# Rotary partners by copies across partition halves, ring slots by filling order, context tiles one ahead, x loaded in the order of use

## The chip, the cores and the metric

One Trainium2 chip, all eight cores. Every core runs the same program on its own share: two context requests of 256 tokens and one latent request of 1024 tokens, so 1536 tokens per core, and nothing is exchanged between cores. The metric is device time in microseconds (us) of the slowest core, for one execution of the whole four-layer network.

## The reference, cut to what matters

```python
for l in range(DEPTH):                      # DEPTH = 4, D_MODEL = 1024
    h = x * (1.0 + sc1) + sh1               # sh/sc/g = silu(cond) @ w_mod[l] + b_mod[l], 6 * 1024 columns
    q, k, v, p = split(h @ w_in[l])         # 512 | 128 | 128 | 512 columns
    q, k = axial_rope(q), axial_rope(k)     # latent tokens alone
    attn = attend(q, k, v)                  # 8 heads of 64, 2 kv heads, window 128 plus all context keys, sink
    pool = pool_mixer(p)                    # 4 groups: centred means, linear map, scale
    x = layer_norm(ALPHA * x + g1 * (concat(attn, pool) @ w_out[l]))
    h = x * (1.0 + sc2) + sh2
    x = layer_norm(ALPHA * x + g2 * conv_ffn(h))   # 1024 -> 2 * 2816, depthwise conv of 3, silu(g) * a, 2816 -> 1024

def rotate(xa, pos):                        # on dims 0..31 with the row, on 32..63 with the column
    x1, x2 = split(xa, 2)                   # two groups of 16 dims
    return xa * cos + concat([-x2, x1]) * sin
```

## The kernel before, in words

Activations are stored feature-major: `xT` (fp32) and `hT` (bf16) hold 8 chunks of 128 features by 1536 tokens. Segment P is the 512 context tokens, segment S the 1024 latent ones. Five programs, one per engine queue, are written out in a fixed order and meet at semaphores; nothing is scheduled at run time.

**Weights** come through a ring of NS = 5 SBUF slots of [128, 4096] bf16. POOL's queue issues each fill as a DMA that reads fp32 and writes bf16. `ring_order` fixes the order of the pieces: `mod` (modulation), `q`, `kv`, `p`, `out`, `up`, `dna` and `dnb` (the first 14 and the last 8 row blocks of the down weight). `fills` chooses the slot of each: that whose occupant is done earliest by `places`, a table of (layer, half, step) at which TensorE finishes with a piece. Occupants with one and the same place are a tie. The wait for the old occupant stands in POOL's own queue, so a fill that waits holds back every later fill and all POOL work behind it. In the feed-forward half one place covers many pieces: all four `dna` pieces, the `mod` piece that is used behind tile (13,'S'), and the `up` piece that ends there have the place 2*HALF-1 = 27.

**Stage A of a layer** (`stage_a` on PE, ACT and DVE) projects twelve units (`UNITS`): four q units, k and v for P; then k (unit 6 = K_S), four q units (7 to 10) and v (11) for S, each into a slot of two PSUM banks. For rotary, ACT copies an S unit's product to SBUF as fp32 in two halves (`q32`, L725), PE multiplies each by a 128x128 fp32 permutation with signs (`rotate`, L463) into another PSUM slot, and DVE forms copy * cos + product * sin in three operations per half (L953, L955, L958 or L962). `rotate` stands two units behind the projection in PE's queue.

**Stage B** (`stage_b`) runs the attention units, the pooling products (`pp`, L571, eight matmuls for each 512 tokens) and, in layer 0, eight `mod` pieces. Its first `pp` product stands behind the first two scores. Then come the output product and LayerNorm (`proj_ln`).

**Feed-forward:** `TILES` lists 22 column blocks j for P and S. In the first 14 the P tiles run three ahead of the S tiles; in the other 8 each P stands directly ahead of its own S. `down_a` (112 + 224 matmuls) runs behind tile (13,'S'), one more `mod` piece behind it, then tile (14,'P').

**Start:** POOL issues four `mod` pieces, `q`, `kv`, `p`; SP issues x (8 chunks of P, 8 of S) and the rotary tables. ACT makes `hT` of P, then of S, then the exponentials of the sinks, then the copies of the first units.

Of the kernel before, what the change touches and what calls it, by code (L numbers as in the profile page):

```python
# [6 lines left out]
F32 = mybir.dt.float32  # L7
# [18 lines left out]
TILES += [(j, sg) for j in range(HALF, 22) for sg in 'PS']  # L26
# [22 lines left out]
K_P, V_P, K_S, Q_S3, V_S = 4, 5, 6, 10, 11  # L49

# [76 lines left out]
EVENTS = ('const', 'vecs', 'constb', 'mod', 'mods', 'coef', 'coefs', 'silu0', 'h0', 'proj', 'rope', 'q32', 'roped', 'rtmp', 'qcopy', 'kvst', 'vcopy',  # L127
# [5 lines left out]
def build_once(known):  # L133
# [8 lines left out]
    rperm_d = dt("rperm", [128, 128], F32, kind="ExternalInput").ap()  # L142
# [15 lines left out]
    with ExitStack() as st:  # L158
# [8 lines left out]
        rperm = sb("rperms", [128, 128], F32)  # L167
# [33 lines left out]
        q32 = [carve(512, F32) for _ in range(2)]  # L201
        t1 = carve(512, F32)
# [14 lines left out]
        def up_before(j, sg):  # L217
            return j - 2 if j > 1 else None

# [70 lines left out]
        def _(e):  # L290
            e.dma_start(out=identb[:], in_=ident_d).then_inc(S['constb'].sem, S['constb'].did('ident', 16))
            def fills():
                full = {}
                for key in ring_order():
# [19 lines left out]
            def layer_loads(l):  # L314
# [4 lines left out]
                if l > 0:  # L319
                    e.wait_ge(S['pv'].sem, S['pv'].at((l - 1, NU - 1)))  # L320
                for kv in range(2):
                    e.dma_start(out=kz[kv][64 * kv:64 * kv + 64, 1536:1792], in_=ck[l, 64 * kv:64 * kv + 64, :]).then_inc(S['kld'].sem, S['kld'].did(l, 16))
# [59 lines left out]
        def _(e):  # L382
            e.dma_start(out=vecs[:], in_=vecs_d).then_inc(S['vecs'].sem, S['vecs'].did('all', 16))
            for sg in 'PS':
                c0, n = SEG[sg][:2]
                for c in range(8):
                    e.dma_start(out=xT[:, c, c0:c0 + n], in_=x_in[c, :, c0:c0 + n]).then_inc(x_ld[sg][c].sem, x_ld[sg][c].did(0, 16))  # L387
            for dst, src in ((rperm[:], rperm_d), (ropeC[:], ropeC_d), (ropeS[:], ropeS_d), (ecf[:], ecf_d)):
# [14 lines left out]
        def _(e):  # L403
# [44 lines left out]
            def wait_h(l, which, sg):  # L448

                if which == 0:  # L450
                    for c in range(8):
                        e.wait_ge(S['h0'].sem, S['h0'].at((sg, c)))
# [4 lines left out]
            def rotate(l, n):  # L457
                s = slot(('rope', l, n))
                if l == 0:
                    e.wait_ge(S['const'].sem, S['const'].at('all'))  # L460
                for h in range(2):
                    e.wait_ge(S['q32'].sem, S['q32'].at((l, n, h)))
                    ins = e.matmul(ps[:, 2 * s + h, :], rperm[:], q32[h], start=True, stop=True)  # L463
                ins.then_inc(S['rope'].sem, S['rope'].did((l, n)))

            def stage_a(l):
                wq, wkv = v3(weights(('q', l)), 8), ring[rings.of(('kv', l))[0]][:, 0:2048].rearrange("p (a b) -> p a b", a=8)
                for step in range(len(UNITS) + 2):
                    if 0 <= step - 2 < len(UNITS) and UNITS[step - 2][0] in 'qk' and UNITS[step - 2][2] == 'S':
                        rotate(l, step - 2)  # L470
                    if step >= len(UNITS):
                        continue
# [13 lines left out]
                    if step == K_P:  # L486
                        ctr[0] = 0
                    elif step == V_P:
                        ctr[0] = 3
                    elif step == K_S:  # L490
                        ctr[0] = 1
                    s = slot(('proj', l, step))
# [19 lines left out]
            def score(l, n):  # L512
# [3 lines left out]
                if n == 0:  # L516
                    e.wait_ge(S['kzero'].sem, S['kzero'].at(1))
                    e.wait_ge(S['qcopy'].sem, S['qcopy'].at((l, K_P)))
                if n == LAST_OF[3] + 1:
                    e.wait_ge(S['roped'].sem, S['roped'].at((l, Q_S3, 1)))  # L520
# [172 lines left out]
        def _(e):  # L693
# [4 lines left out]
            for sg in 'PS':  # L698
                c0, n, _, _, cond = SEG[sg]
                for c in range(8):  # L700
# [3 lines left out]
            e.activation(sinkx[:], vecs[:, V_SINK:V_SINK + 32], AF.Exp).then_inc(S['sinkx'].sem, S['sinkx'].did(0))  # L704
# [6 lines left out]
            def stage_a(l):  # L711
                rope_before = None
                for n, (kind, c, sg) in enumerate(UNITS):
                    if n < K_P:
                        if n > 1 or l == 0:
                            head_copy(l, n)
                        continue
                    s = bank(('proj', l, n))[0] // 2
                    t = ('proj', l, n)
                    e.wait_ge(S['proj'].sem, S['proj'].at((l, n)))  # L720
                    if kind in 'qk' and sg == 'S':
                        for h in range(2):
                            if rope_before is not None:
                                e.wait_ge(S['roped'].sem, S['roped'].at((l, rope_before, h)))
                            e.copy(q32[h], ps[:, 2 * s + h, :]).then_inc(S['q32'].sem, S['q32'].did((l, n, h)))  # L725
                        rope_before = n
                        banks.ended(t, 'q32', (l, n, 1))
                    elif kind == 'k':
# [486 lines left out]
```

## Time and profile before

| | |
|---|---|
| median of 3 runs | 2541.51 us (2539.17 to 2542.07) |
| the profiled execution: its time | 2542.99 us |
| its span, slowest core (6) | 2541.5 us |
| the other cores | 2520.9 to 2540.5 us |
| PE busy | 2160.2 us (85%) |
| DVE, ACT, POOL busy | 1503.4, 1191.5, 618.9 us |
| mean granted TensorE clock of core 6 | 0.941 |
| the chain that ended last | PE 64%, DVE 17%, issue 7%, DMA 5%, ACT 5% |

The span runs from the first to the last instruction of one core. Layers 1 to 3 repeat one pattern of some 615 us; layer 0 has the loads of the start ahead of it. What matters is where PE stood idle and what it was released by: those rows are below.

### The profile page before, as it was taken

To read this page: it belongs to the slowest core of one execution; us is meant where nothing else is said; L and a number is where in the kernel's file an instruction comes from. 1 tells how busy PE (TensorE), PEld (TensorE's weight loads), DVE (VectorE), ACT (ScalarE), POOL (GpSimd) and SP (SyncE) were. 2 spreads that over 40 slices of the span, in tenths; PEclk is the share of its full clock that TensorE was granted. 3 is DMA by queue.
4 is the path that set the end of the run, shared out by engine and by line. 5 is a ranking of instruction groups with operands and counts; after the bars stand their busy time and mean duration, and the time that the engine had idled before them with its cause. 6 is when DMAs were issued, how large, how long until landed. Compare 5 with 4: busy or idle time off the path is not lost.

```text
span 2541.5 us, 36200 instructions; the slowest of 8 cores (2520.9 to 2541.5 us)
## 1 busy us (share of the span) xinstructions
PE 2160.2 (85%) x12432; PEld 1013.8 (40%) x12432; DVE 1503.4 (59%) x2031; ACT 1191.5 (47%) x1585; POOL 618.9 (24%) x581
## 2 busy tenths in 40 slices
PE   2588899969978889988977798996997787999895
PEld 1244344434434434433433443443443443444342
DVE  0255877237657587515565768741756567872566
ACT  1355744024737665303473675520455567550347
POOL 1021154013014025302203304520310420540220
PEclk9789899989989999998999999998998999999898
DMA  9382145255220015607421111543622101220502
GB/s 186 95 134 51 34 73 96 39 99 108 52 44 13 19 28 97 104 17 133 75 46 34 18 34 34 100 75 63 120 42 46 34 18 34 36 50 7 100 1 100
DMA packets 34128, 158.30 MB, mean 62 GB/s; under 512 B 5664, under 2 KB 11040, under 8 KB 19104
## 3 DMA queue, kind: packets, MB, share of 16 engines
q0 software_dynamic: 23120, 139.50, 31.7%
q1 hardware_dynamic: 10832, 16.49, 2.0%
q8 instruction: 106, 1.74, 0.3%
q14 instruction: 70, 0.57, 0.1%
HBM read 287.08 MB, written 8.39 MB: 116 GB/s over the span
## 4 chain that ended last, share of the span: by engine, by line
PE 64%; DVE 17%; issue 7%; DMA 5%; ACT 5%; SPq 1%; DVEq 0%; POOL 0%; ACTq 0%; POOLq 0%
PE ps L442 36%; PE ps L642 10%; PE ps L625 8%; DVE xT L1035 4%; DVE xT L1037 3%; PE ps L571 3%; DMA xT<-x_in 2%; DVE xT L1024 2%; PE ps L523 2%; DMA ring<-w_up 2%; SPq L387 1%; PE ps L433 1%; PE ps L542 1%; DVE U L953 1%; PE ps L463 1%
## 5 line engine op out<-in xcount | busy, mean ns | idle before, releaser
L442 PE MATMUL ps<-hT,ring 128*128 128x512 bf16 x3168 | 721.3, 387 | 93.6 <-DVE U L1066 41.5
L849 ACT ACTIVATE U<-ps,vecs 128x512 f32<-128x512 f32 (+1 forms) x352 | 338.7, 988 | 797.7 <-PE ps L642 506.8
L442 PEld LDWEIGHTS ps<-hT,ring 128*128 128x128 bf16 x3168 | 314.4, 99 | 489.9 <-issue 134.0
L1064 DVE SCALAR_TENSOR_TENSOR U<-ps,vecs,U 128x510 f32<-128x510 f32 (+1 forms) x352 | 356.5, 1013 | 242.3 <-ACT U L849 242.2
L355 POOL TENSOR_TENSOR U<-U 128x512 bf16<-128x512 f32 (+1 forms) x176 | 319.4, 1815 | 663.0 <-ACT U L854 663.0
L625 PE MATMUL ps<-U,ring 128*128 128x512 bf16 x1536 | 376.2, 391 | 17.6 <-DVE U L1066 16.9
L1066 DVE SCALAR_TENSOR_TENSOR U<-ps,vecs,U 128x510 f32<-128x510 f32 (+1 forms) x352 | 357.5, 1016 | 37.0 <-DVE U L1064 0.5
L642 PE MATMUL ps<-hT,ring 128*128 128x512 bf16 x1408 | 326.8, 387 | 43.8 <-DMA ring<-w_up 43.8
L442 PE MATMUL ps<-U,ring 128*128 128x512 bf16 x1344 | 291.2, 379 | 0.9 <-DMA ring<-w_dna 0.9
L625 PEld LDWEIGHTS ps<-U,ring 128*128 128x128 bf16 x1536 | 153.0, 100 | 208.4 <-issue 42.8
L642 PEld LDWEIGHTS ps<-hT,ring 128*128 128x128 bf16 x1408 | 137.5, 99 | 211.1 <-issue 58.6
L1024 DVE SCALAR_TENSOR_TENSOR xT<-ps,coef,xT 128x512 f32<-128x512 f32 x192 | 142.9, 748 | 126.3 <-PE ps L625 126.3
L442 PEld LDWEIGHTS ps<-U,ring 128*128 128x128 bf16 x1344 | 131.1, 98 | 159.4 <-issue 2.3
L749 ACT ACTIVATE U<-ps 128x1024 bf16<-128x1024 f32 x184 | 181.8, 1024 | 25.0 <-PE ps L523 24.2
L1080 DVE SCALAR_TENSOR_TENSOR xT<-ps,coef,xT 128x512 f32<-128x512 f32 (+1 forms) x64 | 65.1, 1017 | 216.6 <-PE ps L442 216.6
L796 ACT CAST U<-xT 128x512 bf16<-128x512 f32 x192 | 117.6, 612 | 130.8 <-DVE xT L1024 117.8
L811 ACT ACTIVATE hT<-xT,coef 128x512 bf16<-128x512 f32 x168 | 136.0, 812 | 70.5 <-DVE xT L1037 69.0
L854 ACT ACTIVATE U<-U 128x512 f32<-128x512 f32 (+1 forms) x176 | 147.1, 836 | 28.7 <-DVE U L1066 28.7
L1035 DVE TENSOR_TENSOR xT<-xT,U 128x512 f32<-128x512 f32 x192 | 131.4, 685 | 39.0 <-ACT U L788 39.0
L1037 DVE TENSOR_TENSOR xT<-xT,U 128x512 f32<-128x512 f32 x192 | 133.0, 693 | 20.1
L304 POOL DMA_DIRECT2D ring<-w_mod x48 | 26.8, 563 | 454.8 <-PE ps L442 196.8
L363 POOL TENSOR_SCALAR xT<-xT,vecs 128x512 f32<-128x512 f32 x168 | 134.6, 808 | 0.9
(89 smaller groups left out, 1765.2 us busy)
## 6 DMA issues: line engine op xcount, KB each, us to landing
ring<-w_mod POOLq DMA_DIRECT2D x48, 1024.0 KB, 11.0
ring<-w_up POOLq DMA_DIRECT2D x44, 1024.0 KB, 9.9
ring<-w_dna POOLq DMA_DIRECT2D x16, 896.0 KB, 9.5
ring<-w_out POOLq DMA_DIRECT2D x8, 1024.0 KB, 8.7
ring<-w_dnb POOLq DMA_DIRECT2D x8, 1024.0 KB, 12.2
y<-xT SPq DMA_DIRECT2D x24, 256.0 KB, 2.0
ring<-w_q POOLq DMA_DIRECT2D x4, 1024.0 KB, 9.2
xT<-x_in SPq DMA_DIRECT2D x8, 512.0 KB, 58.4
```

The source lines that it names most:

```text
L355: e.tensor_tensor(out=mT[:, j % HALF, c0:c0 + n], in0=a_buf[:, 0:n], in1=g_buf[:, 0:n], op=ALU.mult).then_inc(S['gated'].sem, S['gated'].d ...
L442: ins = e.matmul(ps[:, 2 * s + h, :], lhs(k), rhs(k, c0 + h * 512, c0 + (h + 1) * 512), start=k == 0, stop=k == k_n - 1)
L625: ins = e.matmul(ps[:, bk, :], w[:, k, (dc % 4) * 128:(dc % 4 + 1) * 128], rhs, start=k == 0, stop=k == 7)
L642: ins = e.matmul(ps[:, bk, :], w[:, k, o + jj * 128:o + jj * 128 + 128], hT[:, k, 0:512], start=k == 0, stop=k == 7)
L749: e.activation(PT[n % 4], flat(s), AF.Exp, scale=SCALE).then_inc(S['expd'].sem, S['expd'].did((l, n)))
L849: e.activation(buf[:, 0:w], src, AF.Identity, bias=vecs[:, cbc + ch:cbc + ch + 1], scale=vecs[:, cwc + ch:cwc + ch + 1]).then_inc(S['ida'] ...
L854: e.activation(g_buf[:, 0:w], g_buf[:, 0:w], AF.Silu).then_inc(S['silu'].sem, S['silu'].did((l, j, sg)))
L1024: e.scalar_tensor_tensor(out=xv, in0=ps[:, bank(('prod',) + k)[0], :], scalar=cf(l % 2, K_G1P if which == 1 else K_G2P, cond, dc), in1=xv, ...
L1035: e.tensor_tensor(out=xv, in0=xv, in1=lnm[tb % 2], op=ALU.subtract).then_inc(S['cent'].sem, S['cent'].did(k))
L1037: e.tensor_tensor(out=xv, in0=xv, in1=lnq[tb % 2], op=ALU.mult).then_inc(S['norm'].sem, S['norm'].did(k))
L1064: e.scalar_tensor_tensor(out=tv[:, :, 1:L], in0=sv[:, :, 0:L - 1], scalar=vecs[:, c_0:c_0 + 1], in1=tv[:, :, 1:L], op0=ALU.mult, op1=ALU.a ...
L1066: e.scalar_tensor_tensor(out=tv[:, :, 0:L - 1], in0=sv[:, :, 1:L], scalar=vecs[:, c_2:c_2 + 1], in1=tv[:, :, 0:L - 1], op0=ALU.mult, op1=A ...
```

## The change

It has four edits. (1) The columns of `w_q` and of the k part of `w_kv` are permuted on the host, so that the sixteen-dim group x1 of a rotary pair lies in partitions 0 to 63 and its partner x2 at the same place in 64 to 127. ACT then copies the upper half of the PSUM product to the lower half of an SBUF buffer and the other way round (two copies of 64x1024 per unit); DVE forms product * cos + copy * (signed sin) in three operations 1024 wide. `rotate` and its fp32 matrix are gone. The two kv heads now share partitions, so the padded keys `kz` are written whole, by ACT activations that multiply with a column of zeros and ones (`kmask`). The PSUM slots of stage A are named in `SLOT_OF`. (2) Ties of ring slots go to the slot filled longest ago. (3) `TILES` has the P tiles one ahead in the second part too. (4) x is loaded by POOL's queue, P ahead of `q`, S ahead of `p`; `p` waits for S chunk 5; the rotary tables wait for `mod` piece 3; the S chunks of `hT` are split between ACT (even) and DVE (odd), behind the copies of the P units on ACT.

```diff
-TILES += [(j, sg) for j in range(HALF, 22) for sg in 'PS']
+TILES += [(HALF, 'P')]
+for j in range(HALF, 22):
+    TILES += ([(j + 1, 'P')] if j < 21 else []) + [(j, 'S')]
...
+SLOT_OF = {4: 0, 5: 3, 6: 1, 7: 2, 8: 0, 9: 3, 10: 2, 11: 1}
+ROWS_OF = [[slice(64 * half + 32 * kv, 64 * half + 32 * kv + 32) for half in range(2)] for kv in range(2)]
...
+            def load_x(sg):
+                c0, n = SEG[sg][:2]
+                for c in range(8):
+                    e.dma_start(out=xT[:, c, c0:c0 + n], in_=x_in[c, :, c0:c0 + n]).then_inc(x_ld[sg][c].sem, x_ld[sg][c].did(0, 16))
...
-                    i = len(full) if len(full) < NS else min(range(NS), key=lambda j: places.get(full[j], (0, 0, 0)))
-                    full[i] = key
+                    i = n if n < NS else min(range(NS), key=lambda j: (places.get(full[j], (0, 0, 0)), filled[j]))
+                    full[i], filled[i] = key, n
...
+                    if key == ('q', 0):
+                        load_x('P')
+                    elif key == ('p', 0):
+                        load_x('S')
+                        e.dma_start(out=identb[:], in_=ident_d).then_inc(S['constb'].sem, S['constb'].did('ident', 16))
+                        e.wait_ge(x_ld['S'][5].sem, x_ld['S'][5].at(0))
...
-            for dst, src in ((rperm[:], rperm_d), (ropeC[:], ropeC_d), (ropeS[:], ropeS_d), (ecf[:], ecf_d)):
+            e.wait_ge(r_ld[3].sem, r_ld[3].at(('mod', 0, 3)))
+            for dst, src in ((ropeC[:], ropeC_d), (ropeS[:], ropeS_d), (ecf[:], ecf_d)):
...
-                for step in range(len(UNITS) + 2):
-                    if 0 <= step - 2 < len(UNITS) and UNITS[step - 2][0] in 'qk' and UNITS[step - 2][2] == 'S':
-                        rotate(l, step - 2)
...
+                    s = SLOT_OF[step]
+                    claim(('proj', l, step), [2 * s, 2 * s + 1])
...
                     if kind in 'qk' and sg == 'S':
+                        buf = qs[(n - K_S) % 2]
+                        if n == K_S + 2:
+                            e.wait_ge(S['kmask'].sem, S['kmask'].at((l, K_S)))
+                        if n > K_S + 1:
+                            e.wait_ge(S['roped'].sem, S['roped'].at((l, n - 2)))
                         for h in range(2):
-                            if rope_before is not None:
-                                e.wait_ge(S['roped'].sem, S['roped'].at((l, rope_before, h)))
-                            e.copy(q32[h], ps[:, 2 * s + h, :]).then_inc(S['q32'].sem, S['q32'].did((l, n, h)))
+                            e.copy(buf[64 * h:64 * h + 64, 0:1024], flat(s)[64 - 64 * h:128 - 64 * h, :]).then_inc(S['shift'].sem, S['shift'].did((l, n)))
+                        if n == K_S + 1:
+                            e.wait_ge(S['roped'].sem, S['roped'].at((l, K_S)))
+                            for kv in range(2):
+                                e.activation(kz[kv][:, 512:1536], qs[0][:, 0:1024], AF.Copy, scale=kmask[:, kv:kv + 1]).then_inc(S['kmask'].sem, S['kmask'].did((l, K_S)))
...
+                e.wait_ge(S['shift'].sem, S['shift'].at((l, n)))
+                e.tensor_tensor(out=t1[:, 0:1024], in0=flat(s), in1=ropeC[:], op=ALU.mult).then_inc(S['rtmp'].sem, S['rtmp'].did((l, n, 0)))
+                banks.ended(('proj', l, n), 'rtmp', (l, n, 0))
+                e.tensor_tensor(out=buf, in0=buf, in1=ropeS[:], op=ALU.mult).then_inc(S['rtmp'].sem, S['rtmp'].did((l, n, 1)))
+                e.wait_ge(S['rtmp'].sem, S['rtmp'].at((l, n, 1)))
+                out = qT[:, c, 512:1536] if kind == 'q' else buf
+                e.tensor_tensor(out=out, in0=t1[:, 0:1024], in1=buf, op=ALU.add).then_inc(S['roped'].sem, S['roped'].did((l, n)))
```

POOL's queue at the turn between the two feed-forward parts of layer 0, with the ring's slot numbers; the wait names the work that has to end first (`down` is `down_a`, `up` and `mod` are earlier tiles and pieces). Before:

```order
L304 DMA ring3<-w_dna 128x3584 [waits mod]
L304 DMA ring4<-w_dna 128x3584 [waits up]
L355 TENSOR_TENSOR U<-U 128x1024 [waits silu] x2
L304 DMA ring0<-w_dna 128x3584 [waits mod]
L304 DMA ring0<-w_mod 128x4096 [waits down]
L304 DMA ring0<-w_up 128x4096 [waits mod]
L304 DMA ring1<-w_mod 128x4096 [waits up]
```

The same place in the changed program:

```order
L320 DMA ring4<-w_dna 128x3584 [waits up]
L320 DMA ring1<-w_dna 128x3584 [waits mod]
L374 TENSOR_TENSOR U<-U 128x1024 [waits silu] x2
L320 DMA ring0<-w_dna 128x3584 [waits up]
L320 DMA ring2<-w_mod 128x4096 [waits mod]
L320 DMA ring3<-w_up 128x4096 [waits down]
L320 DMA ring4<-w_up 128x4096 [waits down]
```

Before, the next `mod` piece went to slot 0, into which the last `dna` piece had just been put, and the next `up` piece followed it in the same slot. Now `mod` goes to slot 2, whose `mod` piece is used ahead of `down_a`, and `up` to slot 3, which holds the first `dna` piece.

PE's queue in stage A of layer 0, from k and v of P to the first pooling product (L463 is the rotary permutation, L523 and L522 are scores, L571 and L570 the pooling product). Before:

```order
L506 MATMUL ps<-ring,hT 128x256 x32
L442 MATMUL ps<-hT,ring 128x512 x32
L463 MATMUL ps<-U,rperms 128x512 x2
L442 MATMUL ps<-hT,ring 128x512 x16
L463 MATMUL ps<-U,rperms 128x512 x2
L442 MATMUL ps<-hT,ring 128x512 x16
L501 MATMUL ps<-ring,hT 128x128 x64
L523 MATMUL ps<-U,kz 128x512 x4
L571 MATMUL ps<-hT,ring 128x512 x8
```

Now:

```order
L504 MATMUL ps<-ring,hT 128x256 x32
L458 MATMUL ps<-hT,ring 128x512 x80
L499 MATMUL ps<-ring,hT 128x128 x64
L522 MATMUL ps<-U,kz 128x512 x4
L570 MATMUL ps<-hT,ring 128x512 x8
```

The five pairs of fp32 matmuls between the projections are gone, and the projections of S follow one another.

POOL's queue at the start, now (before, the x rows stood in SP's queue ahead of the rotary tables, and `w_kv` and `w_p` followed `w_q` here):

```order
L300 DMA xT<-x_in 128x512 x8
L320 DMA ring4<-w_q 128x4096
L320 DMA ring0<-w_kv 128x2048 [waits mod]
L300 DMA xT<-x_in 128x1024 [waits mod]
L300 DMA xT<-x_in 128x1024 x7
L320 DMA ring1<-w_p 128x4096 [waits x_ld_S5]
```

All x chunks have moved into the queue of the weights, P behind the four `mod` pieces and S behind `kv`.

## Rows read from the trace of the kernel before

**Rows 1.** Waits of PE: engine, line, releaser: us in total, times, longest us.

```profile
PE ps L463 <- ACT U L725: 20.5, 19, 2.0
```

**Rows 2.** Timeline, turn of layer 0: start, us, engine, line, tiles, count [idle before <-releaser].

```profile
450.17 66.64 PE L442 MATMUL ps<-U,ring 128*128 128x512 bf16 x308 [0.44 <-DMA ring<-w_dna]
451.01 0.59 POOL L304 DMA_DIRECT2D ring<-w_dna  x1
...
517.35 0.53 POOL L304 DMA_DIRECT2D ring<-w_mod  x1 [65.75 <-PE ps L442]
526.43 0.99 PE L433 MATMUL ps<-scT,ring 128*128 128x2 bf16 x32 [9.62 <-DMA ring<-w_mod]
...
539.18 6.10 PE L642 MATMUL ps<-hT,ring 128*128 128x512 bf16 x16 [11.77 <-DMA ring<-w_up]
...
552.02 3.62 PE L642 MATMUL ps<-hT,ring 128*128 128x512 bf16 x16
```

**Rows 3.** Timeline of PE, the same turn in layers 1, 2 and 3.

```profile
1141.13 0.99 PE L433 MATMUL ps<-scT,ring 128*128 128x2 bf16 x32 [9.54 <-DMA ring<-w_mod]
1152.72 6.52 PE L642 MATMUL ps<-hT,ring 128*128 128x512 bf16 x16 [10.60 <-DMA ring<-w_up]
...
1757.56 0.99 PE L433 MATMUL ps<-scT,ring 128*128 128x2 bf16 x32 [9.15 <-DMA ring<-w_mod]
1769.30 5.45 PE L642 MATMUL ps<-hT,ring 128*128 128x512 bf16 x16 [10.75 <-DMA ring<-w_up]
...
2368.26 6.33 PE L642 MATMUL ps<-hT,ring 128*128 128x512 bf16 x16 [10.66 <-DMA ring<-w_up]
```

**Rows 4.** Timeline, end of the feed-forward tiles of layer 0.

```profile
632.13 7.03 PE L625 MATMUL ps<-U,ring 128*128 128x512 bf16 x24 [4.22 <-DVE U L1066]
```

**Rows 5.** Timeline, stage A of layer 1.

```profile
713.36 9.50 PE L442 MATMUL ps<-hT,ring 128*128 128x512 bf16 x32 [9.73 <-ACT hT L811]
...
715.06 1.01 ACT L738 COPY U<-ps 128x1024 f32<-128x1024 f32 x1
...
724.41 3.62 PE L442 MATMUL ps<-hT,ring 128*128 128x512 bf16 x16
...
746.51 3.74 PE L501 MATMUL ps<-ring,hT 128*128 128x128 bf16 x64
...
758.26 2.18 PE L571 MATMUL ps<-hT,ring 128*128 128x512 bf16 x7 [4.03 <-DVE U L955]
```

**Rows 6.** Timeline, stage B of layer 1: DVE's sums, one of them beside POOL.

```profile
768.78 1.24 DVE L927 TENSOR_TENSOR U<-U 128x1039 f32<-128x1039 f32 x1
...
784.70 1.09 POOL L344 TENSOR_SCALAR_AFFINE_SELECT U<-U 128x1024 bf16<-128x1024 bf16 x1 [2.55 <-ACT U L749]
785.00 1.89 DVE L927 TENSOR_TENSOR U<-U 128x1039 f32<-128x1039 f32 x1
```

**Rows 7.** DMA queues over the first 90 us: packets, MB written, share of 16 engines.

```profile
q0 software_dynamic: 2288, 9.21, 62.3%
q1 hardware_dynamic: 3024, 8.10, 29.7%
```

**Rows 8.** Timeline of the start.

```profile
38.82 0.99 PE L433 MATMUL ps<-scT,ring 128*128 128x2 bf16 x32 [6.95 <-DMA ring<-w_mod]
...
51.70 9.24 PE L481 MATMUL ps<-hT,ring 128*128 128x512 bf16 x32 [11.88 <-ACT hT L702]
...
62.50 3.66 PE L506 MATMUL ps<-ring,hT 128*128 128x256 bf16 x32
...
82.59 2.58 ACT L702 ACTIVATE hT<-xT,coef 128x1024 bf16<-128x1024 f32 x2 [0.33 <-DMA xT<-x_in]
85.19 1.28 ACT L704 ACT_TABLE_LOAD   x1
...
87.82 9.95 PE L442 MATMUL ps<-hT,ring 128*128 128x512 bf16 x32 [21.66 <-ACT U L708]
...
131.99 3.18 PE L571 MATMUL ps<-hT,ring 128*128 128x512 bf16 x8 [3.27 <-DVE U L955]
```

More of the change, by code:

```diff
@@ L124, in end @@
         return self.ends.get(key)
[L127 removed]
+EVENTS = ('const', 'vecs', 'constb', 'mod', 'mods', 'coef', 'coefs', 'silu0', 'h0', 'h0v', 'proj', 'shift', 'kmask', 'roped', 'rtmp', 'qcopy', 'kvst', 'vcopy',
           'border', 'pp', 'p32', 'psum', 'dT', 'pmap', 'poolT', 'kvout', 'kld', 'vld', 'sinkx', 'kzero', 'vones',
@@ L200, in build_once @@
         dTt = {'P': carve(256, BF16), 'S': carve(512, BF16)}
-        q32 = [carve(512, F32) for _ in range(2)]
-        t1 = carve(512, F32)
+        qs = [sA, carve(1040, F32)]
+        t1 = sB
         PT = [carve(512, BF16) for _ in range(4)]
@@ L218, in up_before, with h0_of @@
             return j - 2 if j > 1 else None
+        def h0_of(sg, c):
+            return 'h0v' if sg == 'S' and c % 2 == 1 else 'h0'
         cur[0] = 6144
@@ L455, in wait_h @@
                     e.wait_ge(S['hA'].sem, S['hA'].at((l, which, tb, 7)))
[L457 to L464, printed above, removed]
             def stage_a(l):
                 wq, wkv = v3(weights(('q', l)), 8), ring[rings.of(('kv', l))[0]][:, 0:2048].rearrange("p (a b) -> p a b", a=8)
-                for step in range(len(UNITS) + 2):
-                    if 0 <= step - 2 < len(UNITS) and UNITS[step - 2][0] in 'qk' and UNITS[step - 2][2] == 'S':
-                        rotate(l, step - 2)
-                    if step >= len(UNITS):
-                        continue
+                for step in range(len(UNITS)):
                     kind, c, sg = UNITS[step]
@@ L717, in stage_a @@
                         continue
+                    if l == 0 and n == K_S:
+                        e.activation(sinkx[:], vecs[:, V_SINK:V_SINK + 32], AF.Exp).then_inc(S['sinkx'].sem, S['sinkx'].did(0))
+                        first_h('S', range(0, 8, 2))
                     s = bank(('proj', l, n))[0] // 2
@@ L872, in _ @@
             for kv in range(2):
-                e.memset(kz[kv][64 - 64 * kv:128 - 64 * kv, :], 0.0).then_inc(S['kzero'].sem, S['kzero'].did(kv))
+                for half in range(2):
+                    e.memset(kmask[ROWS_OF[kv][half], kv:kv + 1], 1.0)
+                    e.memset(kmask[ROWS_OF[kv][half], 1 - kv:2 - kv], 0.0)
+                e.memset(kz[kv][:, 1536:1792], 0.0).then_inc(S['kzero'].sem, S['kzero'].did(kv))
             e.wait_ge(S['vecs'].sem, S['vecs'].at('all'))
@@ L966, in stage_a @@
+                e.wait_ge(S['rtmp'].sem, S['rtmp'].at((l, n, 1)))
+                out = qT[:, c, 512:1536] if kind == 'q' else buf
+                e.tensor_tensor(out=out, in0=t1[:, 0:1024], in1=buf, op=ALU.add).then_inc(S['roped'].sem, S['roped'].did((l, n)))
+                e.wait_ge(S['roped'].sem, S['roped'].at((l, n)))
             def stage_a(l):
                 if l == 0:
+                    e.wait_ge(S['coef'].sem, S['coef'].at(('start', 0)))
+                    for c in range(1, 8, 2):
+                        e.wait_ge(x_ld['S'][c].sem, x_ld['S'][c].at(0))
+                        e.tensor_scalar(out=hT[:, c, 512:1536], in0=xT[:, c, 512:1536], scalar1=cf(0, K_A1, 1, c), scalar2=cf(0, K_B1, 1, c), op0=ALU.mult, op1=ALU.add).then_inc(S['h0v'].sem, S['h0v'].did(('S', c)))
@@ L1122, in _constants @@
     S = np.zeros((128, 1024), np.float32)
-    for p in range(128):
-        d = p % 64
-        pos = row if d < 32 else col
-        f = inv[(d % 32) % 16]
-        ang = (pos * f).astype(np.float32)
-        C[p] = np.cos(ang)
-        S[p] = np.sin(ang)
-    R = np.zeros((128, 128), np.float32)
-    for m in range(128):
-        if (m % 32) < 16:
-            R[m + 16, m] = -1.0
-        else:
-            R[m - 16, m] = 1.0
+    for r in range(128):
+        pos = row if (r % 32) < 16 else col
+        ang = (pos * inv[r % 16]).astype(np.float32)
+        C[r] = np.cos(ang)
+        S[r] = np.sin(ang) * (-1.0 if r < 64 else 1.0)
     ident = np.eye(128, dtype=np.float32)
```

99 lines of the change are left out of this document (42 added, 57 removed).

## The prediction

> **What bounds the kernel now.** Start with the table of busy times: TensorE (PE) has 85%, every other engine under 60%. So the end is set by PE and by what PE waits for, and the question for each edit is which idle stretch of PE it takes away. PE's timeline shows four kinds. The longest stands at the turn between the two feed-forward parts: in layer 0 the down product ends at 450.17 + 66.64 = 516.8, and PE then waits 9.62 us for a `mod` piece and 11.77 us for an `up` piece [rows 2]. POOL issued that `mod` fill at 517.35 because it had waited 65.75 us for the down product itself [rows 2]. The reader is to see that this is no lack of bandwidth: a fill takes some 9 us from issue to use, and it is issued 66 us late. The same turn stands in layers 1 and 2, and in layer 3 with the `up` piece alone [rows 3]. The second kind is stage A: from the start of unit K_S to the first pooling product 44.9 us pass in layer 1 [rows 5] (as many in layers 2 and 3) and 131.99 - 87.82 = 44.2 in layer 0 [rows 8], though the projections in it are worth half of that. The third is the start: K_S begins at 87.82, after 21.66 us of idleness [rows 8]. The fourth is a wait of 4.22 us ahead of the last output product of each layer [rows 4].
>
> **Ring slots by filling order.** The tie at place 27 sent the `mod` piece to slot 0, the one filled last. Now it goes to a slot whose occupant is used just ahead of the down product, so POOL issues it with the last `dna` fill, at 451 [rows 2], some 66 us before it is wanted. The `up` piece goes into the first `dna` piece's slot, free after six of the sixteen groups of the down product, about 470, so it lands before 485. Both are there at 516.8. What goes: the idle times, and the slow first 16 matmuls behind them (6.10, 6.52, 5.45 and 6.33 us where a warm set has 3.62). Layer 0: 9.62 + 11.77 + 2.48 = 23.9. Layer 1: 9.54 + 10.60 + 2.90 = 23.0. Layer 2: 9.15 + 10.75 + 1.83 = 21.7. Layer 3: 10.66 + 2.71 = 13.4 [rows 2, 3]. Sum 82.0 us. What is late next? The following fills still wait for the last `dna` piece: `mod` at 517, then `up` 9 behind it. From the two turns' rows a fill is used 9 to 10 us after its issue, a second one some 7 us later, so `up` 9 is there at about 534; it is wanted behind four P tiles (some 3.5 us each), three S tiles of twice that and three `mod` pieces, some 37 us after the turn, at 554. Twenty microseconds of cover. Lower bound of this term: one fill of 9.5 us reappears in each layer (44); upper bound 84, with nothing left.
>
> **Context tiles ahead.** This changes which tile is last but one, not which is last. The 4.22 us [rows 4] are a wait for DVE's second pass over the banks of tile (21,'S'), and the count of slots taken is unchanged, so the same tile holds the first bank that the output product wants. I take 0; if instead the wait was for the gate of (21,'P'), which now comes a tile earlier, 4 x 4.22 = 17 us would go.
>
> **Rotary by copies.** PE loses twenty fp32 matmuls per layer and its waits for the copies (20.5 us in all [rows 1]). The new queue, from K_S = 0, by rows 5: 32 matmuls cold 9.5, three sets of 16 at 3.5 (3.62 less the overlap of a row's end with the next) 10.5, v 3.6: 23.6. ACT: two copies of 64x1024 per unit; the nearest row is 1.01 us for 128x1024 from PSUM [rows 5], half the partitions being no shorter, and I take that. So the first unit, done at about 5.9 (9.5 less a warm set), is copied by 8.2. DVE: three operations of 1024; nearest 1.24 for 1039 [rows 6], with a semaphore between two of them about 3.95 per unit. Five units run from 8.4 to about 28.8. PE asks for a slot of an earlier unit three times: unit 10 wants unit 7's, free when DVE has read it (13.7; PE comes at 16.4), v wants unit 6's (9.7), the first score wants unit 8's (18.2). None holds PE. The second score wants v's own slot, copied by ACT at 24.9: about 1 us of waiting. The first pooling product begins at about 25.7, against 44.9 and 44.2 now. Gain 3 x 19.2 + 18.5 = 76.1 us. DVE is still busy with rotary for 3 us behind that point, but its next work, the first normalisation, is wanted only 5 us behind it; the S scores come later still. The two masked copies of k cost ACT 2 us between two units, where ACT waits for DVE anyway. Without that cover they would cost 8 us in four layers. Bounds: copies at half their price change nothing (DVE leads); at twice the price ACT leads and the stage ends about 10 us later per layer.
>
> One thing works against it. POOL's 24 corrections of x stand behind two fills that wait for stage A, so they now lie later relative to stage B, beside DVE. A DVE sum took 1.24 us, and 1.89 beside a POOL operation [rows 6]. I take one such surcharge and a little for its neighbour: 1 us in each of layers 1 to 3, -3 us; the far end is below, as a rival. The Trainium skill (GPSIMD Engine Reference, Specifications) says that GPSIMD's SBUF interfaces are shared with VectorE and contend with instructions that have two SBUF inputs; by that rule two of the three rotary operations are exposed, and the trace agrees, 1.89 against 1.24.
>
> **x in the order of use.** Over the first 90 us the two queues took 92% of the DMA engines, so the start is bound by bytes, and order is what can be gained. The weight queue took 0.623 x 90 = 56.1 us for 9.21 MB written, that is 6.4 us for a `mod` piece of 1.05 MB; SP's took 26.7 us for 8.10 MB, 3.3 us per MB [rows 7]. In the new order, from 3 us on: four `mod` pieces 25.6 and the vectors 1.8, so 31 (now the fourth is used at 38.82 [rows 8]); P of x (2.1 MB) 6.9, the rotary tables beside it 3.9, so 41; `q` 6.4, so 48; `kv` 3.2; S of x (4.2 MB) 13.8, so 65. PE begins with q at about 48 (now 51.70) and is through v of P after the same 14.5 us (51.70 to 62.50 + 3.66 [rows 8]), at 62.5. Then ACT: two copies of v (1.0 + 0.6), the table load and the sinks 1.5, four S chunks at 1.29 each 5.2 [rows 8], so 70.8 at the earliest; DVE's four chunks end earlier. K_S begins at about 71 instead of 87.8: gain 16.8. Bounds: if S of x lands no earlier than it does now, 3; if ACT's tail were hidden, 22. `p` and two `mod` pieces now come behind S, done at about 84, and are wanted from 97 on: cover 13 us. The Trainium skill (DMA: Bandwidth & Descriptors, Issuing engine by pattern) speaks against this edit: it gives plain loads to Sync and calls that path generally faster. With its first-byte latencies, about 1 against 0.6 us, sixteen chunks one after the other would lose 6.4 us, an estimate from that page, and the sum would be 2376; no row here shows x on POOL's queue, and rival B is the form that this objection takes in rows.
>
> **Sum.** 82.0 + 0 + 76.1 - 3 + 16.8 = 171.9 us off the profiled execution's 2543.0 gives 2371.1; that execution lies 1.5 above the median of the runs shown, so 2370. A change of 0.2% (5 us) is about what a measurement of this kernel can tell from none.
>
> **Rivals.** (A) *The wait at the turn moves on.* Freed from the first late fill, PE meets the next: `mod` and `up` 9 still wait for the last `dna` piece. For it: POOL's waits stand in one queue. Against it: 20 us of cover. One fill back per layer costs 38 us: 2408. Chance 7%. (B) *The start gives nothing.* The DMA engines are as full as before, and if x on POOL's queue is slower than 3.3 us per MB, or the tables and `q` squeeze it, K_S starts at 85: 2384. 9%. (C) *DVE becomes the bound of stage A.* With POOL beside it, each unit has two operations of 1.89 instead of 1.24: 6.5 us more for five units, so DVE ends at 35 and the first normalisation comes 4 us late; with as much again in stage B's sums, 8 us in three layers: 2394. Against it: POOL starts its corrections only when v's product is done, at about 24. 9%. (D) *The copies across halves are slow,* and the kernel ends slower. Then ACT leads, and the stage lasts 10 + 10c for a copy of c us. The other edits bring 96 us, 24 per layer, so it decides from 10 + 10c = 44.6 + 24, c = 5.9 us; at 8 us the time is about 2630. The nearest row has 1.01 us, for whole partitions, and none has a shift across halves. 2%. (E) *More than I count goes:* the 17 us at the layers' ends as well: 2353. 5%.
>
> **How the numbers follow.** The forecast, within 2358 to 2382, has 67%; A 7, B 9, C 9, D 2, E 5; 1% is left for no change within 0.2%. The range 2350 to 2394 takes in the forecast, B, C and E and leaves out A, D and no change, 10%, with some room for what I have not thought of. Only D is slower. So faster 0.97, same 0.01, slower 0.02.
>
> **What would show it.** At the turn: POOL's `mod` fill issued some 60 us ahead of the end of the down product, and no idle PE there in any layer. In stage A: no fp32 matmuls, copies of about 1 us, DVE operations of about 1.25, and 25 to 26 us from K_S to the first pooling product. At the start: K_S at about 71, with ACT's last S chunk as its releaser. The 4.2 us at the end of each layer still there. The prediction is wrong if PE's idle time at the turn comes back at a later `up` or `mod` piece, or if stage A takes over 30 us.

## The result, and the profile after

After the change the kernel takes **2408.2 us** (median of 8 runs, 2406.3 to 2409.7) against 2541.7 before: ratio **0.948, 95% interval 0.9465 to 0.9487**, so 133.5 us went where 171.9 were predicted. The forecast of 2370 (2350 to 2394) was 38 us too low.

The times of the experiments below are of executions in which no die was slowed, one to four for each kernel, and since the profiled execution of after lies 22 us above its median (cores 2 and 3 at a granted clock of 0.76 to 0.79 in part of layer 0), the start is read from core 7.

The profile's waits of PE (engine, line, releaser: us in total, times, longest us) show what is new:

```profile
PE ps L541 <- DVE U L999: 57.4, 21, 14.3
...
PE ps L624 <- DVE U L1078: 17.2, 4, 4.5
...
PE ps L458 <- DMA ring<-w_dna: 1.7, 3, 0.7
```

No wait for a `mod` or `up` piece is left at the turn, and the one at the end of each layer [rows 4] is still there. The 14.3 us are new. PE's product of the attention weights with V waits for DVE, once in each of layers 1 to 3 (the rows of all engines come from one timeline, start, us, engine, line, tiles, count [idle before <-releaser]; here stage A of layer 1):

```profile
675.41 3.57 PE L458 MATMUL ps<-hT,ring 128*128 128x512 bf16 x8 [10.31 <-ACT hT L820]
...
681.45 2.04 ACT L730 COPY U<-ps 64x1024 f32<-64x1024 f32 x2 [2.89 <-PE ps L458]
...
699.56 1.23 DVE L966 TENSOR_TENSOR U<-ps,ropeCs 128x1024 f32<-128x1024 f32 x1 [0.17 <-DVE U L971]
700.70 17.49 DVE L968 TENSOR_TENSOR U<-U,ropeSs 128x1024 f32<-128x1024 f32 x1
718.30 1.23 DVE L971 TENSOR_TENSOR U<-U 128x1024 bf16<-128x1024 f32 x1
...
699.89 17.23 POOL L382 TENSOR_SCALAR xT<-xT,vecs 128x512 f32<-128x512 f32 x23
...
700.64 1.67 PE L570 MATMUL ps<-hT,ring 128*128 128x512 bf16 x7
...
721.22 0.60 PE L541 MATMUL ps<-U 128*128 128x65 bf16 x8 [14.16 <-DVE U L999]
```

This answers to [rows 5]. Stage A does what was predicted: 700.64 - 675.41 = 25.2 us from K_S to the first pooling product (25.7 predicted, 44.9 before), copies of 1.02 us. But the second rotary product of the last unit lasts 17.49 us instead of 1.22. POOL's 23 corrections of x run from 699.89 to 717.12, and the product ends at 718.19, 1.07 us behind them. The pooling product doesn't need it and starts on time; everything behind it in DVE's queue is late, the attention's normalisation (L999) first, and PE waits for that. POOL's corrections take 0.75 us each: POOL gives way to nothing.

The turn of layer 0, to be held against [rows 2]:

```profile
436.53 63.83 PE L458 MATMUL ps<-U,ring 128*128 128x512 bf16 x289 [0.57 <-DMA ring<-w_dna]
...
437.84 0.54 POOL L320 DMA_DIRECT2D ring<-w_mod  x1
455.36 0.53 POOL L320 DMA_DIRECT2D ring<-w_up  x1 [16.98 <-PE ps L458]
...
503.00 0.94 PE L449 MATMUL ps<-scT,ring 128*128 128x2 bf16 x32
504.02 6.85 PE L641 MATMUL ps<-hT,ring 128*128 128x512 bf16 x31
```

The `mod` piece is issued 65 us ahead of its use, the `up` piece 49 us, and PE has no idle time between 499.76 and 554.

The start, on core 7, to be held against [rows 8]:

```profile
33.26 0.99 PE L449 MATMUL ps<-scT,ring 128*128 128x2 bf16 x32 [5.24 <-DMA ring<-w_mod]
50.08 9.28 PE L484 MATMUL ps<-hT,ring 128*128 128x512 bf16 x32 [15.82 <-issue]
...
66.18 1.28 ACT L718 ACT_TABLE_LOAD   x1
...
67.61 4.62 ACT L702 ACTIVATE hT<-xT,coef 128x1024 bf16<-128x1024 f32 x4
...
72.69 20.27 PE L458 MATMUL ps<-hT,ring 128*128 128x512 bf16 x80 [8.12 <-ACT hT L702]
...
98.21 1.89 PE L570 MATMUL ps<-hT,ring 128*128 128x512 bf16 x8
```

K_S begins at 72.7 (71 predicted, 87.8 before), released by ACT's last S chunk. Nothing is shut out in layer 0: POOL has no corrections there.

### The profile page after: what moved, and what is told of

Read it like the earlier page. It is cut to its first block, busy times and chain, and to the rows that moved or that the text cites. A ratio compares the mean times of both kernels' runs of the same rounds, so it can differ in the third digit from the quotient of the medians.

```text
span 2428.4 us, 35639 instructions; the slowest of 8 cores (2392.8 to 2428.4 us)
## 1 busy us (share of the span) xinstructions
PE 2115.3 (87%) x12140; PEld 1005.4 (41%) x12352; DVE 1529.1 (63%) x1975; ACT 1213.5 (50%) x1589; POOL 623.4 (26%) x605
## 4 chain that ended last, share of the span: by engine, by line
PE 65%; DVE 17%; ACT 7%; issue 6%; DMA 3%; POOL 1%; DVEq 0%; another core or an unknown queue 0%; ACTq 0%; POOLq 0%
PE ps L458 36%; PE ps L641 10%; PE ps L624 9%; DVE xT L1047 4%; DVE xT L1049 3%; PE ps L570 3%; DVE U L968 3%; DVE xT L1036 2%; PE ps L522 2%; DMA ring<-w_q 2%; ACT U L758 2%; PE ps L541 1%; PE ps L449 1%; DMA ring<-w_dna 1%; PE ps L596 1%
## 5 line engine op out<-in xcount | busy, mean ns | idle before, releaser
L458 PE MATMUL ps<-hT,ring 128*128 128x512 bf16 x3119 | 716.3, 387 | 81.7 <-DVE U L1078 39.6
L858 ACT ACTIVATE U<-ps,vecs 128x1024 f32<-128x1024 f32 (+1 forms) x352 | 338.5, 988 | 725.8 <-PE ps L641 428.1
L374 POOL TENSOR_TENSOR U<-U 128x1024 bf16<-128x1024 f32 (+1 forms) x176 | 319.4, 1815 | 624.9 <-ACT U L863 624.9
L1076 DVE SCALAR_TENSOR_TENSOR U<-ps,vecs,U 128x1023 f32<-128x1023 f32 (+1 forms) x352 | 356.4, 1012 | 191.1 <-ACT U L858 191.0
L1078 DVE SCALAR_TENSOR_TENSOR U<-ps,vecs,U 128x1023 f32<-128x1023 f32 (+1 forms) x352 | 357.5, 1016 | 37.7 <-DVE U L1076 1.4
L641 PE MATMUL ps<-hT,ring 128*128 128x512 bf16 x1355 | 313.4, 383 | 3.6
L758 ACT ACTIVATE U<-ps 128x1024 bf16<-128x1024 f32 x184 | 182.6, 1024 | 68.9 <-PE ps L522 68.2
L863 ACT ACTIVATE U<-U 128x1024 f32<-128x1024 f32 (+1 forms) x176 | 147.2, 836 | 23.8 <-DVE U L1078 23.8
L541 PE MATMUL ps<-U 128*128 128x65 bf16 x1472 | 80.2, 201 | 70.1 <-DVE U L999 57.4
L522 PE MATMUL ps<-U,kz 128*128 128x512 bf16 x368 | 122.8, 421 | 12.7 <-ACT U L758 8.3
## 6 DMA issues: line engine op xcount, KB each, us to landing
ring<-w_up POOLq DMA_DIRECT2D x44, 1024.0 KB, 10.1
```

The source lines that it names most:

```text
L374: e.tensor_tensor(out=mT[:, j % HALF, c0:c0 + n], in0=a_buf[:, 0:n], in1=g_buf[:, 0:n], op=ALU.mult).then_inc(S['gated'].sem, S['gated'].d ...
L458: ins = e.matmul(ps[:, 2 * s + h, :], lhs(k), rhs(k, c0 + h * 512, c0 + (h + 1) * 512), start=k == 0, stop=k == k_n - 1)
L522: ins = e.matmul(ps[:, 2 * s + kv, :], kz[kv][:, kb * 128:(kb + 1) * 128], qT[:, :, qb * 128:(qb + 1) * 128], start=True, stop=True)
L641: ins = e.matmul(ps[:, bk, :], w[:, k, o + jj * 128:o + jj * 128 + 128], hT[:, k, 0:512], start=k == 0, stop=k == 7)
L758: e.activation(PT[n % 4], flat(s), AF.Exp, scale=SCALE).then_inc(S['expd'].sem, S['expd'].did((l, n)))
L858: e.activation(buf[:, 0:w], src, AF.Identity, bias=vecs[:, cbc + ch:cbc + ch + 1], scale=vecs[:, cwc + ch:cwc + ch + 1]).then_inc(S['ida'] ...
```

## The experiments

Theory T1: DVE's operation with two SBUF inputs, started right behind another DVE operation without a pause, is shut out by POOL for as long as POOL's operations follow each other. Rivals: the length of the operation, its writing in place, any DVE operation at all beside POOL. "Shut out" means held until POOL's run of corrections is over, as in the 17.49 us above. The expectations number their rivals anew from job to job; what T2, T3 and T4 stand for is said in each.

| kernel | us (runs) | ratio to before in the same job | longest second product, us | PE's longest wait for L999, us |
|---|---|---|---|---|
| after | 2408.2 (8) | 0.948 [0.9465, 0.9487] | 17.6 | 14.3 |
| e1_defer | 2372.8 (3) | 0.927 [0.921, 0.934] | 1.22 | 2.3 |
| e2_wait | 2367.1 (3) | 0.925 [0.916, 0.934] | 1.87 | 2.2 |
| e3_apart | 2413.5 (4) | 0.943 [0.939, 0.948] | 17.6 | 14.3 |
| e4_halves | 2413.4 (4) | 0.944 [0.938, 0.949] | 16.9 | 14.4 |
| f4_swap | 2373.5, 2374.8 | none | 1.23 (another: 10.1) | 10.0 |
| h1_gap | 2368.9 (3) | 0.932 [0.930, 0.934] | 1.22 | 1.8 |
| h2_past | 2405.0 (3) | 0.946 [0.944, 0.948] | 17.7 | 14.3 |
| h3_wait | 2360.5 (4) | 0.930 [0.925, 0.936] | 1.88 | 2.2 |

Each job ran on a chip of its own, and the kernel before took some 10 us more in the job of the e kernels than in the others, so times are compared inside a job first: e1, e2 lie 41 to 46 us below e3, e4; h1 and h3 lie 36 and 44 us below h2.

**POOL kept away, or DVE made to wait.** e1: POOL's first twelve corrections wait for the last rotary sum.

```diff
                 if l > 0:
+                    e.wait_ge(S['roped'].sem, S['roped'].at((l, Q_S3)))
                     for k in range(12):
```

> POOL waits for the last rotary unit before its run of 24 corrections of x in layers 1 to 3; nothing else changes. All theories of a lock-out by that run expect DVE's second rotary product at 1.2 us in all 20 cases instead of 17.5 in three, PE's 14.2 us waits for the first normalisation gone, and 3 x 14 = 42 us less: about 2366. The rival that DVE's sums are locked out instead, once the run lies beside stage B, expects a DVE operation of some 10 us or more there and less than half of the gain (2388 or more).

e2 (and h3, the same kernel on another chip): DVE waits for the first product ahead of the second.

```diff
                 banks.ended(('proj', l, n), 'rtmp', (l, n, 0))
+                e.wait_ge(S['rtmp'].sem, S['rtmp'].at((l, n, 0)))
                 e.tensor_tensor(out=buf, in0=buf, in1=ropeS[:], op=ALU.mult).then_inc(S['rtmp'].sem, S['rtmp'].did((l, n, 1)))
```

> DVE waits for its first rotary product before it starts the second (one semaphore wait more per unit, some 0.1 us). Theory T1, that an operation which is started behind another without a wait between cannot get in while POOL runs back to back: the 17.5 us are gone, 1.2 to 2 us each, time about 2367. T2 (the cause is that the product is written over its own input), T3 (its length of 1024) and T4 (any operation with two SBUF inputs that is started inside the run): no change, 2408.

> The changed kernel with DVE's wait for the first product's end ahead of the second, once more, on the chip of the other three: 2366 to 2371 as at first, second products under 2 us.

Both take the shut-out away. In e2 DVE's products and POOL's corrections lie beside each other all the same (timeline of layer 1):

```profile
681.35 22.00 POOL L382 TENSOR_SCALAR xT<-xT,vecs 128x512 f32<-128x512 f32 x23
...
681.61 1.23 DVE L966 TENSOR_TENSOR U<-ps,ropeCs 128x1024 f32<-128x1024 f32 x1 [0.17 <-DVE U L972]
682.94 1.74 DVE L969 TENSOR_TENSOR U<-U,ropeSs 128x1024 f32<-128x1024 f32 x1
684.78 1.61 DVE L972 TENSOR_TENSOR U<-U 128x1024 bf16<-128x1024 f32 x1
```

The product now takes its turn after 0.5 us, the sum after 0.4, and POOL's 23 corrections take 22.00 us instead of 17.23: there POOL gives way. So in e2 a wait of about 0.2 us per unit (1.33 from start to start instead of 1.14) buys 14 us per layer. h3 was expected at 2366 to 2371 and came out at 2360.5, on another chip.

**In place, and length.** e3 writes the product to a buffer of its own; e4 makes it in two halves of 512.

```diff
-                e.tensor_tensor(out=buf, in0=buf, in1=ropeS[:], op=ALU.mult).then_inc(S['rtmp'].sem, S['rtmp'].did((l, n, 1)))
+                e.tensor_tensor(out=qm[:], in0=buf, in1=ropeS[:], op=ALU.mult).then_inc(S['rtmp'].sem, S['rtmp'].did((l, n, 1)))
...
```

> The second rotary product is written to a buffer of its own, not over its input. T2 (in place) expects the 17.5 us gone and 2366; T1 (no wait between), T3 (length) and T4 (any operation with two SBUF inputs) expect no change, 2408.

```diff
+                for h in range(2):
+                    hs = slice(512 * h, 512 * h + 512)
+                    ins = e.tensor_tensor(out=buf[:, hs], in0=buf[:, hs], in1=ropeS[:, hs], op=ALU.mult)
...
```

> The second rotary product in two operations of 512, in place, with no wait between. T3 (length) expects about 0.7 us each, at most 1.1 beside POOL, and about 2367. T1, T2 and T4 expect one of the halves to last 17 us, and 2408.

Neither helps: 17.6 us in e3, and 16.9 us in e4 for the first half, which ends 0.54 us behind POOL's last correction. But e3 holds a comparison of its own, since the cores share nothing and not all were shut out equally often: 17 of its 24 last products (8 cores, layers 1 to 3) lasted over 17 us, none on core 4, one on core 6, two on cores 3 and 5, three on the others. Its spans by core:

```profile
core 2: 2413.4 us, clock 0.949
core 3: 2393.8 us, clock 0.955
core 4: 2366.4 us, clock 0.961
...
core 6: 2379.6 us, clock 0.958
```

None: 2366.4. One: 2379.6. Two: 2388.8 and 2393.8. Three: 2402.5 to 2413.4. Between the means of these groups lie 12 to 18 us for each shut-out. Core 4 ran at the time of e1 and e2 with the changed kernel's order of operations.

**Which wait.** h2 puts a wait between the two products that was fulfilled long ago.

```diff
                 banks.ended(('proj', l, n), 'rtmp', (l, n, 0))
+                e.wait_ge(S['const'].sem, S['const'].at('all'))
                 e.tensor_tensor(out=buf, in0=buf, in1=ropeS[:], op=ALU.mult).then_inc(S['rtmp'].sem, S['rtmp'].did((l, n, 1)))
```

> The changed kernel with a semaphore wait ahead of the second rotary product that was fulfilled long ago (the constants' load), instead of one for the first product's end. Theory T1a, that what matters is that the operation before it has ended before this one starts: such a wait lets the product start right behind the first one as in the changed kernel, the product is shut out for some 17 us in layers 1 to 3, and the time stays at 2408. Theory T1b, that any wait between the two operations breaks the overlap, fulfilled or not: products under 2 us and 2366 to 2373.

```profile
677.68 1.23 DVE L966 TENSOR_TENSOR U<-ps,ropeCs 128x1024 f32<-128x1024 f32 x1 [0.17 <-DVE U L972]
678.82 17.58 DVE L969 TENSOR_TENSOR U<-U,ropeSs 128x1024 f32<-128x1024 f32 x1
```

The product starts 1.14 us behind a product of 1.23, ahead of its end, as in the changed kernel, and is shut out. T1a holds: it's not the wait as an instruction that helps, but that the operation before has ended.

**A pause in POOL.** h1 leaves DVE alone, and each of POOL's first twelve corrections waits for the one before.

```diff
                     for k in range(12):
+                        if k > 0:
+                            e.wait_ge(S['xaff'].sem, S['xaff'].at((l - 1, 2, (k - 1) // 8, (k - 1) % 8)))
                         affine(l - 1, 2, k)
```

> The changed kernel with a semaphore wait between each two of POOL's first twelve corrections per layer (each waits for the one before it), DVE's code as in the changed kernel. Theory T1, that DVE's operation is shut out as long as POOL's operations follow each other without a pause: the pause lets it in, the second rotary product stays under 4 us everywhere, and the time falls to 2368 to 2376. Rival T4, that a shut-out operation waits for the whole batch of corrections however they are spaced (POOL is always back first): 17 us and 2408 as before, or longer since POOL's batch is longer.

```profile
680.33 0.77 POOL L382 TENSOR_SCALAR xT<-xT,vecs 128x512 f32<-128x512 f32 x1
681.33 1.66 POOL L382 TENSOR_SCALAR xT<-xT,vecs 128x512 f32<-128x512 f32 x1 [0.23 <-POOL xT L382]
...
681.14 1.22 DVE L970 TENSOR_TENSOR U<-U,ropeSs 128x1024 f32<-128x1024 f32 x1
```

POOL's pause of 0.23 us is enough: DVE's product starts in it at 681.14 and lasts 1.22, and it is POOL's second correction that lasts 1.66. T4, that the operation waits for the whole batch however it is spaced, falls.

**The other order.** f4 makes the product from SBUF first, behind the wait for ACT, and the one from PSUM second (their semaphore counts change places too).

```diff
...
+                e.tensor_tensor(out=buf, in0=buf, in1=ropeS[:], op=ALU.mult).then_inc(S['rtmp'].sem, S['rtmp'].did((l, n, 0)))
+                e.tensor_tensor(out=t1[:, 0:1024], in0=flat(s), in1=ropeC[:], op=ALU.mult).then_inc(S['rtmp'].sem, S['rtmp'].did((l, n, 1)))
...
```

> The changed kernel with the two rotary products in the other order: first buf times ropeS (two SBUF inputs, behind the semaphore wait for ACT's copies), then PSUM times ropeC (one input from PSUM), with no wait between them. Theory T1, that an operation with two SBUF inputs is shut out when it starts right behind another one, without a wait, while POOL runs back to back: no operation has that place any more, so no rotary operation over 2.5 us, PE's waits for DVE at the first pooling product under 2.5 us, and about 2369 to 2373 us as with the wait added. Theory T2, that any operation started without a wait is shut out, whatever it reads: the PSUM product takes 17 us in layers 1 to 3 and the time stays at 2408 to 2413. Theory T3, that the first of the pair is safe only because it starts ahead of POOL's run: then also T1's times, but with the semaphore wait of the sum as the next exposed place, and some operation there over 5 us.

```profile
673.92 18.98 POOL L382 TENSOR_SCALAR xT<-xT,vecs 128x512 f32<-128x512 f32 x23
...
674.74 1.22 DVE L967 TENSOR_TENSOR U<-ps,ropeCs 128x1024 f32<-128x1024 f32 x1
...
683.29 0.68 DVE L1009 CAST U<-ps 128x512 bf16<-128x512 f32 x1
683.89 10.10 DVE L941 TENSOR_TENSOR U<-U 128x1039 f32<-128x1039 f32 x1
694.09 0.16 DVE L952 TENSOR_TENSOR U<-U,ecfs 128x1 f32<-128x1 f32 x1
```

T2 falls: the PSUM product, without a wait beside POOL's run, takes 1.22. But T1 was too hopeful and T3 partly right: the next operation that reads two SBUF tensors without a pause, the pooling sum behind a cast, starts at 683.89 and ends at 693.99, again 1.09 behind POOL's last correction. That happened at 5 of 24 places (8 cores, layers 1 to 3), and it costs some 10 us of PE where it does.

**All runs together.** From the starts and ends in the traces of before, after and the twelve experiments, on all cores, one can count DVE's tensor-tensor operations with two SBUF inputs that start during a run of four or more corrections on POOL, more than 1.7 us ahead of its end and in a correction of under 0.9 us. Behind a pause of DVE: 381, the longest 1.89 us. Without one (the start lies some 80 ns ahead of the last operation's end): 537. Of these 89 lasted 10.1 to 17.7 us: 66 end 1.07 to 1.09 us behind POOL's run, and 23 are first halves of e4, which end 0.54 behind it. The other 448 lasted at most 1.92 us, so in these traces no shut-out came without the pause missing, but the missing pause does not bring it by itself, and T1 as worded is too strong. Among the 537 the moment counts too: of 192 that started between 0.06 us ahead of and 0.28 us behind the start of one of POOL's corrections 89 were shut out, of the other 345 none. Of the 381, 264 started in that window as well, and none was shut out; so the pause saves even at that moment. What decides among the 192 stays open, and so does what happens inside the chip.

**The terms apart.** Three kernels build the change up from the one before: the tie-break, then the tiles, then the start; the rotary edit is the rest. Their edits are the lines of the diff shown above.

```diff
...
-    i = len(full) if len(full) < NS else min(range(NS), key=lambda j: places.get(full[j], (0, 0, 0)))
+    i = n if n < NS else min(range(NS), key=lambda j: (places.get(full[j], (0, 0, 0)), filled[j]))
...
```

> The kernel before with one edit: a tie between ring slots goes to the slot filled first. By the prediction's term for the ring 82.0 us go, so about 2460 us, and no idle PE at the turn between the two feed-forward parts in any layer; stage A keeps its fp32 products and its 44 to 45 us. If rival A were at work (the wait moves on to a later mod or up piece) 44 us would go instead, about 2498. The lock-out of DVE by POOL's corrections should not appear, since each of the rotary operations in this kernel starts behind a semaphore wait: the longest of them stays under 2 us.

```diff
-TILES += [(j, sg) for j in range(HALF, 22) for sg in 'PS']
+TILES += [(HALF, 'P')]
+for j in range(HALF, 22):
+    TILES += ([(j + 1, 'P')] if j < 21 else []) + [(j, 'S')]
```

> The kernel before with two edits: the ring's tie-break and the context tiles one ahead. The prediction's term for the tiles is 0, so the same time as with the ring alone, within 3 us; the wait ahead of the last output product stays at about 4.2 us. The other case: that wait goes, and 17 us with it.

```diff
+                    if key == ('q', 0):
+                        load_x('P')
+                    elif key == ('p', 0):
+                        load_x('S')
...
-            for sg in 'PS':
...
+                        first_h('S', range(0, 8, 2))
```

> The kernel before with all edits except the rotary one: ring, tiles, and x on the weight queue in the order of use with half of the S part of h0 on DVE. By the prediction's terms 82.0 + 0 + 16.8 us go: about 2443, with K_S of layer 0 at 71. The profile of the changed kernel had K_S at 72 to 73, so 2444 to 2446. If this was a gain of the rotary edit and not of the order, K_S stays at 85 or later and the time is that of ring and tiles alone. What is left to the changed kernel's 2408 is then the rotary edit with its lock-out: some 76 less 43, so 33 to 37 us.

Before, on this chip, took 2540.7 (median of 5). The ring alone took 2458.5 (one run), 82 us less, where 82.0 were predicted. Ring and tiles took 2459.9 and 2460.1, so the tiles bring nothing; ratio 0.966 [0.956, 0.976]. With the start it is 2446.4 (3 runs), 13.6 less; ratio 0.961 [0.953, 0.969], an interval too wide for the step itself, but the place is seen in the trace, K_S of layer 0 in f3 with ACT's last chunk as its releaser:

```profile
71.31 9.66 PE L454 MATMUL ps<-hT,ring 128*128 128x512 bf16 x32 [8.13 <-ACT hT L715]
```

From there to after's 2408.2 the rotary edit brought 38 us, and to the kernels without the shut-out (2360 to 2373) 73 to 86. f1 was expected to be free of the lock-out, and its rotary operations were; but a pooling sum (L927) lasted 2.7 us there and ended 1.07 to 1.09 us behind POOL's run, as 80 such sums of 2.1 to 2.7 us did in before, f1, f2 and f3: the shut-out stood in the old order too, in another operation and near the run's end.

**A better version.** g1 adds to e2 that DVE makes all S chunks of the first h.

```diff
-            return 'h0v' if sg == 'S' and c % 2 == 1 else 'h0'
+            return 'h0v' if sg == 'S' else 'h0'
...
-                        first_h('S', range(0, 8, 2))
...
```

> The changed kernel with the wait ahead of the second rotary product, and with all eight S chunks of layer 0's first h on DVE instead of four on ACT. In the changed kernel ACT's last S chunk ends 8.1 us after PE could have begun K_S; DVE's chunks last 0.81 us each against ACT's 1.2 to 1.3 and follow the arrival of x. Expected: K_S of layer 0 at 65 to 66 instead of 72 to 73, no wait of 8 us ahead of it, and 6 to 8 us less than with the wait alone: 2359 to 2364. The other theory, that x of S itself is late (its last chunk lands only at about 72): no change, 2366 to 2371.

```profile
66.48 0.81 DVE L979 TENSOR_SCALAR hT<-xT,coef 128x1024 bf16<-128x1024 f32 x1 [0.35 <-DMA xT<-x_in]
...
67.65 17.43 PE L458 MATMUL ps<-hT,ring 128*128 128x512 bf16 x80 [0.74 <-DVE hT L979]
```

K_S begins at 67.65 instead of 72.86 (h3, same core), a little later than expected, since x itself lands until 66.4. The two times, 2354.9 and 2367.2, beside h3's 2357.2 to 2378.6 (median 2360.5), do not settle whether the 5 us reach the end. The spans by die (four cores) tell more: where all four had a granted clock above 0.945, the slowest of them took 2352.0 us with g1 (median of 10 dies) and 2356.7 with h3 (9 dies), on the same chip, so most of the 5 us do. The version that surely beats both kernels is e2's, 2360 to 2367 us, 41 to 48 us below after.

## Why the prediction was wrong

*Ring:* right. 82 us in f1 (one run), no idle PE at the turn, fills issued 65 and 49 us ahead; rival A did not occur.

*Tiles:* right, nothing; PE's 4.2 us at the end of each layer stay.

*Start:* right in place, a little too large. K_S at 72.7 on core 7 and 71.3 in f3 against 71; 13.6 us gained in f3 against 16.8. Rival B did not occur, and neither did the 6.4 us of the objection by issuing engine: q started at 50.1 (48 predicted), and K_S came 0.3 to 1.7 us late.

*Rotary in stage A:* right as far as the first pooling product: 25.2 us against 25.7, 1.02 us for a copy across halves; rival D did not occur.

*The step that failed* is the term "1 us in each of layers 1 to 3, -3 us" for POOL's corrections beside DVE. The collision was foreseen, its size was not: PE waited 14.2 us for the late normalisation once in each of the three layers, where its longest such wait without the shut-out is 2.2 us (e2), and on one chip the kernels without it are 36 us (h1) and 44 us (h3) faster than h2. Rival C had the place, the first normalisation late, but as a surcharge on two operations of every unit, priced at 8 us in each of three layers (2394). With 36 to 44 in place of 3 the forecast becomes 2403 to 2411, against 2408.2 measured; with the wait of e2, which takes the shut-out away, the time is 2360 to 2367 against the predicted 2370. That these come so near is in part luck: the start brought 3.2 us less than predicted, and the rotary edit without the shut-out 73 to 86 us against 76.1.

The price was taken from one operation that had its turn after 0.65 us, 1.89 against 1.24 [rows 6], beside a single POOL operation. Three things were missed. The first is that [rows 6] shows two sums beside POOL, not one, since the sum of 1.24 us at 768.78 lies inside a run of corrections:

```profile
751.39 20.03 POOL L363 TENSOR_SCALAR xT<-xT,vecs 128x512 f32<-128x512 f32 x23
```

The run ends at 771.42. That sum started without a pause too, and there POOL paid: its correction from 768.92 on took 1.75 us instead of 0.76. So the two rows were not a price with and without POOL, but two outcomes of a meeting with POOL, in which once POOL and once DVE was held. The second is that the diff has no wait between the two products, while every rotary operation of before stood behind one (the semaphore that the prediction counts "between two of them" stands ahead of the sum). The third is that the trace of before held the dearer case, in layer 2, where the prediction had looked at layer 1:

```profile
1383.38 2.65 DVE L927 TENSOR_TENSOR U<-U 128x1039 f32<-128x1039 f32 x1
...
1365.89 19.06 POOL L363 TENSOR_SCALAR xT<-xT,vecs 128x512 f32<-128x512 f32 x23
```

The same sum, 2.65 us, ends 1.08 us behind POOL's run (1384.95). There it started only 1.6 us before the run's end; the change put an operation in that position at the run's beginning, 16.4 us before its end. A duration that ends with another engine's last operation is to be read as a lock and not as a surcharge, and its price is what is left of that engine's run. The Trainium skill (SBUF — State Buffer, SBUF: two separate sides and Who interferes with whom) states that a DVE instruction with two SBUF inputs contends with a GpSimd instruction that reads SBUF, and that whoever issues first has the shared pair for that whole instruction. The trace agrees on which operations collide (beside POOL's runs no DVE operation with a PSUM input took over 1.23 us in any trace); on how long the two differ: by that rule the product would wait for one correction, 0.75 us at most, as in e2, and in the changed kernel it waited for 21 more.

## What to carry to other kernels

Ahead of moving DVE work beside a run of GpSimd work, list its operations with two SBUF tensors that follow another without a wait for its end, and price each at up to the rest of GpSimd's run, not at a share. The cure is cheap on either side: a wait for the operation ahead, or a pause between GpSimd's operations. And read a surcharge in every layer: one that grows with the distance to the other engine's end is a lock.

## What the runs showed of the hardware that was not expected

Of the 24 last products of after 22 were shut out for 17.5 to 17.7 us, all ending 1.07 to 1.08 us behind POOL's last correction; POOL's corrections kept 0.75 us each. With a pause on either side both engines take turns: DVE's operations took up to 0.7 us longer, POOL's up to some 1 us. A wait between two DVE operations, with a cost of 0.2 us per unit, made the kernel 44 us faster (h3 against h2).
